# Router of a mixture-of-experts layer: high and low weight parts in one stationary matrix

## The diff under test

The router weights' high part fills all 100 columns of one stationary matrix; the low part of the 20 real columns is then written over its columns 32 to 51. One pass with the high part of the tokens and one with the low part give, in PSUM rows 0 to 19, the products with the high weights, and in rows 32 to 51 those with the low weights; the product of the two low parts, which was left out before, is now in the sum. VectorE takes rows 0 to 19 out with the bias and ScalarE rows 32 to 51, per 256 tokens; each is transposed, and VectorE adds the two. Each router call has a PSUM bank of its own. On ScalarE the order in a pair becomes norm, split, norm, split, and on VectorE product, split, product, split, where the two norms or products came before the two splits.

```diff
-        rpadS = hi_lo(region("rpad_split", RP + 64 * KB, 8 * KB, F32R), 0, KD, 100)
-        lgT = work[0:NR, 3 * D:4 * D]
+        rstack = region("rpad_split", RP + 64 * KB, KD * 100, F32R).rearrange("p (k r) -> p k r", k=KD)
+        lgT = work[0:64, 3 * D:4 * D]
...
-            a(rpadS[0], rpad, ACT.Copy).then_inc(pad_hi, 1)
+            a(rstack, rpad, ACT.Copy).then_inc(pad_hi, 1)
             for i in range(0, NT + 2, 2):
                 if i < NT:
                     wait_evac(act, TIDX["w_mo", 3, i // 2])
-                    for q in range(2):
+                for q in range(2):
+                    if i < NT:
                         norm_rstd(i + q, x1, hn[:, i + q, :])
-                if i:
-                    for q in range(i - 2, i):
-                        act.wait_ge(h_trans, JF + q + 1)
+                    if i:
+                        act.wait_ge(h_trans, JF + i + q - 1)
                         for z in range(2):
-                            a(hS[0][:, HALF * z:HALF * (z + 1), q * P:(q + 1) * P],
-                              psum[:, 4 + 2 * (q % 2) + z, :].rearrange("p (k s) -> p k s", k=HALF),
+                            a(hS[0][:, HALF * z:HALF * (z + 1), (i + q - 2) * P:(i + q - 1) * P],
+                              psum[:, 4 + 2 * q + z, :].rearrange("p (k s) -> p k s", k=HALF),
                               ACT.Copy).then_inc(hi_part, 1)
+            for q in range(NQR):
+                act.wait_ge(rt_pe, q + 1)
+                a(lgT[32:32 + NR, 2 * q * P:2 * (q + 1) * P], psum[32:32 + NR, q, 0:2 * P], ACT.Copy).then_inc(lgT_lo, 1)
...
-            v.tensor_tensor(rpadS[1], rpad, rpadS[0].bitcast(F32), ALU.subtract).then_inc(pad_lo, 1)
+            v.tensor_tensor(rstack[:, :, 32:32 + NR], rpad[:, :, 0:NR], rstack[:, :, 0:NR].bitcast(F32),
+                            ALU.subtract).then_inc(pad_lo, 1)
...
-                    for q in range(2):
+                for q in range(2):
+                    if i < NT:
                         dve.wait_ge(rs_done, JF + i + q + 1)
                         v.scalar_tensor_tensor(hn[:, i + q, :], x1[:, i + q, :], rstd[:, i + q:i + q + 1], gffn,
                                                ALU.mult, ALU.mult).then_inc(h_made, 1)
-                if i:
-                    for q in range(i - 2, i):
+                    if i:
                         for z in range(2):
...
-            for hf in range(NH2):
-                dve.wait_ge(rt_pe, hf + 1)
-                v.tensor_scalar(lgT[:, hf * BANK:(hf + 1) * BANK], psum[0:NR, hf, :], rbias[:], None,
+            for q in range(NQR):
+                dve.wait_ge(rt_pe, q + 1)
+                v.tensor_scalar(lgT[0:NR, 2 * q * P:2 * (q + 1) * P], psum[0:NR, q, 0:2 * P], rbias[:], None,
                                 ALU.add).then_inc(lgT_done, 1)
-            dve.wait_ge(rt_pe, NH2 + 1)
-            link(v.tensor_copy(lg, psum[:, 2, 0:NT * NR].rearrange("p (t r) -> p t r", t=NT)))
+            dve.wait_ge(rt_pe, NQR + 1)
+            link(v.tensor_copy(lg, psum[:, 4, 0:NT * NR].rearrange("p (t r) -> p t r", t=NT)))
+            link(v.tensor_tensor(lg, lg, psum[:, 6, 0:NT * NR].rearrange("p (t r) -> p t r", t=NT), ALU.add))
...
             def router(q):
+                o = psum[0:100, q, 0:2 * P]
                 pe.wait_ge(hT_part, 2 * (JF + 2 * (q + 1)))
-                last = product(psum[0:100, q // 2, (q % 2) * 2 * P:(q % 2 + 1) * 2 * P], lambda z, k: rpadS[z][:, k, :],
-                               lambda z, k: hS[z][:, k, 2 * q * P:2 * (q + 1) * P], KD)
-                if q % 2:
-                    last.then_inc(rt_pe, 1)
+                for k in range(KD):
+                    for z in range(2):
+                        last = te.matmul(o, rstack[:, k, :], hS[z][:, k, 2 * q * P:2 * (q + 1) * P],
+                                         start=(k == 0 and z == 0), stop=(k == KD - 1 and z == 1))
+                last.then_inc(rt_pe, 1)
...
             for i in range(NT):
-                pe.wait_ge(lgT_done, i // HALF + 1)
-                last = te.transpose(psum[:, 2, i * NR:(i + 1) * NR], lgT[:, i * P:(i + 1) * P], ident[0:NR, 0:NR])
+                pe.wait_ge(lgT_done, i // 2 + 1)
+                pe.wait_ge(lgT_lo, i // 2 + 1)
+                for at in (0, 32):
+                    last = te.transpose(psum[:, 4 + at // 16, i * NR:(i + 1) * NR], lgT[at:at + NR, i * P:(i + 1) * P],
+                                        ident[at:at + NR, at:at + NR])
```

More of the change, by code:

```diff
@@ L279, in hybrid_layer @@
         gate_scaled = sem("gate_scaled")
-        wpad_in, lgT_done = sem("wpad_in"), sem("lgT_done")
+        wpad_in, lgT_done, lgT_lo = sem("wpad_in"), sem("lgT_done"), sem("lgT_lo")
+        NQR = NT // 2
         sc_ready, mx_done, p_done, pn_done, pt_ready, pt_done = (
@@ L903, in _ @@
             act.sem_inc(y_evac, 1)
-            act.wait_ge(rt_pe, NH2)
+            act.wait_ge(rt_pe, NQR)
             for q in range(2):
@@ L1324, in _ @@
                                                ALU.mult, ALU.mult).then_inc(h_made, 1)
-                if i:
-                    for q in range(i - 2, i):
+                    if i:
                         for z in range(2):
-                            sl = (slice(None), slice(HALF * z, HALF * (z + 1)), slice(q * P, (q + 1) * P))
-                            dve.wait_ge(hi_part, 2 * (JF + q) + z + 1)
-                            v.tensor_tensor(hS[1][sl], psum[:, 4 + 2 * (q % 2) + z, :].rearrange("p (k s) -> p k s", k=HALF),
+                            sl = (slice(None), slice(HALF * z, HALF * (z + 1)), slice((i + q - 2) * P, (i + q - 1) * P))
+                            dve.wait_ge(hi_part, 2 * (JF + i + q - 2) + z + 1)
+                            v.tensor_tensor(hS[1][sl], psum[:, 4 + 2 * q + z, :].rearrange("p (k s) -> p k s", k=HALF),
                                             hS[0][sl].bitcast(F32), ALU.subtract).then_inc(hT_part, 1)
-            for hf in range(NH2):
-                dve.wait_ge(rt_pe, hf + 1)
-                v.tensor_scalar(lgT[:, hf * BANK:(hf + 1) * BANK], psum[0:NR, hf, :], rbias[:], None,
+            for q in range(NQR):
+                dve.wait_ge(rt_pe, q + 1)
+                v.tensor_scalar(lgT[0:NR, 2 * q * P:2 * (q + 1) * P], psum[0:NR, q, 0:2 * P], rbias[:], None,
                                 ALU.add).then_inc(lgT_done, 1)
-            dve.wait_ge(rt_pe, NH2 + 1)
-            link(v.tensor_copy(lg, psum[:, 2, 0:NT * NR].rearrange("p (t r) -> p t r", t=NT)))
+            dve.wait_ge(rt_pe, NQR + 1)
+            link(v.tensor_copy(lg, psum[:, 4, 0:NT * NR].rearrange("p (t r) -> p t r", t=NT)))
+            link(v.tensor_tensor(lg, lg, psum[:, 6, 0:NT * NR].rearrange("p (t r) -> p t r", t=NT), ALU.add))
             def over4(col):
@@ L1368, in _ @@
             v.tensor_tensor(M, re["A1"], re["A2"], ALU.add).then_inc(rt_dve, 1)
-            dve.wait_ge(rt_pe, NH2 + 2)
+            dve.wait_ge(rt_pe, NQR + 2)
             flat = re["pos"].rearrange("p t g e -> p t (g e)")
```

## The program it belongs to

```python
h = rmsnorm(x, ln_ffn[l])            # 1024 tokens x 1024
t = h.reshape(-1, D)
p_g = softmax(t @ w_rg + b_rg)                              # 4 group logits
onehot_g = one_hot(argmax(p_g), N_GROUPS)
e_logits = (t @ w_re + b_re).reshape(n_tok, 4, 4)           # 16 expert logits
e_sel = einsum('nge,ng->ne', e_logits, onehot_g)
top_w, top_i = top_k(softmax(e_sel), 2)
...
y = y + einsum('nef,efd->nd', silu(a) * u * gate[:, g, :, None], w_e2[g])
```

## The kernel as it stood

| | before |
|---|---|
| time, median of three | 1537.4 us |
| profiled execution: time, span | 1538.02 us, 1536.3 us |
| mean granted TensorE clock | 0.964 |
| TensorE busy | 1412.6 us (92%) |
| VectorE, ScalarE busy | 733.3 us (48%), 636.2 us (41%) |
| chain that ended last | PE 83%, DVE 7%, issue 4%, ACT 4% |
| router matmuls | 96, median 0.28 us, 1012.5 to 1029.4 us |

### Its profile

How to read it: one execution, slowest core, us unless ns; L and a number is a source line. 1 busy time by engine, 2 the same in 40 slices (tenths; PEclk the granted TensorE clock), 3 DMA queues, 4 the chain that set the end, 5 groups by cost and what they waited for, 6 DMA issues and landing times.

```text
span 1536.3 us, 21471 instructions
## 1 busy us (share of the span) xinstructions
PE 1412.6 (92%) x8389; PEld 1207.3 (79%) x8390; DVE 733.3 (48%) x826; ACT 636.2 (41%) x955; POOL 174.7 (11%) x273
## 2 busy tenths in 40 slices
PE   5999999899988888999999888999999999999980
PEld 4789998688944447999887558998888888888870
DVE  6545406612055552327402422358564455885557
ACT  6223314211166662117322421245454544875553
POOL 2000012000044440000000000001111111221110
PEclk7999999999999999999999989999999999999995
DMA  4111100111000013214211010177786666997678
GB/s 146 55 55 55 30 26 1 55 55 55 1 1 0 1 54 139 83 33 160 72 39 30 0 41 28 70 265 277 263 330 232 218 218 224 383 398 263 241 280 328
DMA packets 95530, 200.06 MB, mean 130 GB/s; under 512 B 4252, under 2 KB 39192, under 8 KB 95464
## 3 DMA queue, kind: packets, MB, share of 16 engines
q1 hardware_dynamic: 87640, 171.49, 30.9%
q0 software_dynamic: 7824, 27.64, 4.8%
HBM read 173.43 MB, written 25.69 MB: 130 GB/s over the span
## 4 chain that ended last, share of the span: by engine, by line
PE 83%; DVE 7%; issue 4%; ACT 4%; POOL 1%; DMA 1%; SPq 0%; POOLq 0%; DVEq 0%; ACTq 0%
PE psum L1524 15%; PE psum L1525 14%; PE psum L1526 14%; PE psum L1860 9%; PE psum L1851 6%; PE psum L1853 6%; PE psum L1852 6%; PE psum L1775 2%; PE psum L1706 2%; PE psum L1833 1%; PE psum L1707 1%; PE psum L1511 1%; ACT work L858 1%; PE psum L1878 1%; PE psum L1716 1%
## 5 line engine op out<-in xcount | busy, mean ns | idle before, releaser
L1524 PE MATMUL psum<-w_split,act_split 128*128 128x256 f32 x896 | 256.5, 286 | 10.8 <-DVE act_split L1250 5.0
L1526 PE MATMUL psum<-w_split,act_split 128*128 128x256 f32 x896 | 255.4, 285 | 0.0
L1525 PE MATMUL psum<-w_split,act_split 128*128 128x256 f32 x896 | 255.4, 285 | 0.0
L1524 PEld LDWEIGHTS psum<-w_split,act_split 128*128 128x128 f32 x896 | 174.1, 194 | 12.8 <-DVE act_split L1250 5.9
L1851 PE MATMUL psum<-act_split,xT_split 128*128 128x256 f32 (+1 forms) x576 | 183.3, 318 | 0.4 <-DVE xT_split L1435 0.4
L1853 PE MATMUL psum<-act_split,xT_split 128*128 128x256 f32 (+1 forms) x576 | 183.4, 318 | 0.0
L1852 PE MATMUL psum<-act_split,xT_split 128*128 128x256 f32 (+1 forms) x576 | 183.4, 318 | 0.0
L1525 PEld LDWEIGHTS psum<-w_split,act_split 128*128 128x128 f32 x896 | 174.1, 194 | 0.1
L1526 PEld LDWEIGHTS psum<-w_split,act_split 128*128 128x128 f32 x896 | 173.9, 194 | 0.0
L1524 PE MATMUL psum<-act_split,w_split 128*128 128x512 f32 x384 | 152.0, 396 | 9.3 <-DVE w_split L991 9.3
L1525 PE MATMUL psum<-act_split,w_split 128*128 128x512 f32 x384 | 151.4, 394 | 0.0
(11 more groups left out here) (308 smaller groups left out, 2361.1 us busy)
## 6 DMA issues: line engine op xcount, KB each, us to landing
expert_raw_b<-in_w_e SPq DMA_DIRECT2D x64, 1024.0 KB, 8.4
expert_raw_a<-in_w_e SPq DMA_DIRECT2D x32, 1024.0 KB, 5.9
arena<-in_w_in SPq DMA_DIRECT2D x14, 1024.0 KB, 5.1
arena<-in_x SPq DMA_DIRECT2D x16, 512.0 KB, 6.8
arena<-expert_rows SPq DMA_DIRECT2D x16, 512.0 KB, 9.7
arena<-in_w_out SPq DMA_DIRECT2D x4, 1024.0 KB, 5.3
arena<-in_w_mk SPq DMA_DIRECT2D x4, 1024.0 KB, 5.2
arena<-in_w_mv SPq DMA_DIRECT2D x4, 1024.0 KB, 5.3
```

The lines of the kernel that those rows point to most:

```text
L1524: te.matmul(o, lhs(0, k), rhs(0, k), start=(k == 0), stop=False)
L1525: te.matmul(o, lhs(0, k), rhs(1, k), start=False, stop=False)
L1526: last = te.matmul(o, lhs(1, k), rhs(0, k), start=False, stop=(k == n - 1))
```

## Forecast, written ahead of the run

Bound by one serial stretch from the last output-projection tile to the first expert block: 4.4 us earlier at the router's end, less 0.5 and 0.3, nets 3.6; 1537.4 - 3.6 = 1533.8 us, range 1531.8 to 1536.4.

## Measured

The edit hardly moved the run time (-0.41%).

The changed kernel took 1530.66 us (median of six runs, 1529.21 to 1532.47) against 1536.95 us (median of six, 1535.79 to 1539.13). The ratio is 0.9959, with a 95% interval of 0.9946 to 0.9972: 6.3 us less, between 4.3 and 8.3.

What follows compares the result with a forecast made beforehand.

Steps and rivals of the forecast that it cites:

- The serial stretch carries its time to the end: Behind the router, placement, gather and expert blocks hang on this chain, so all 3.6 us saved reach the kernel's end.
- The alternated order (norm, split, norm, split) frees the seventh tile's transposes 1.6 us earlier: Before the second router call: the fifth tile's low part starts near 1014.8, the seventh tile's transposes near 1016.1, not 1017.74.
- The slow clock moves forward with them, and the second router call stays mostly at 0.21 us a matmul: Second router call: the slow span shifts along with the earlier transposes, so the call's fewer matmuls save 0.9 us net.
- The third and fourth router call save 0.95 us each: Last two router calls: each drops 8 matmuls at 0.12 us; the last still ends 1.9 us after the eighth tile's low part.
- Sixteen logit transposes for eight cost 0.5 us, the addition 0.3: After the last router call: twelve transposes take 1.3 us where evacuation and gap took 0.8; VectorE's 128x160 addition about 0.32.
- The way to a slower kernel, a clock low through the whole router: Router calls, logit transposes and 48 fillers stay at low clock, ending 2.0 us later, at 1539.4 us; slower had chance 0.05.

## Afterwards

### Why the prediction had the direction right and the size wrong

The changed kernel took 6.3 us less where 3.6 had been forecast. The main cause of the outcome is a shorter serial stretch between the last output projection and the choice of experts (from the last residual addition to the first reduction of the logits): 14.8 us in place of 20.3, in two profiles of each kernel, within 0.02 us. Of these 5.5 us, 2.4 belong to the stacked weights (two router passes for three), 1.6 to the earlier release of the seventh tile's transposes, and 1.6 to a clock that no longer falls.

- **The serial stretch carries its time to the end: right.** The prediction held that nothing behind it absorbs the gain. From the first reduction of the logits to the end the kernel before took 504.99 and 504.61 us, the changed one 504.42 and 504.49.
- **The alternated order (norm, split, norm, split) frees the seventh tile's transposes 1.6 us earlier: right.** Measured 1.60 us. A split that had stood behind both norm products of the next pair stands behind the first alone. With the new order alone, and the three router passes kept, the kernel took 1533.82 us against 1537.27.
- **The slow clock moves forward with them, and the second router call stays mostly at 0.21 us a matmul: wrong, and the step that failed.** I took the slow span for a fixed part of the stretch. It was the answer to TensorE's own wait of 2.17 us ahead of these transposes. The alternated order starts them earlier and so cuts that wait: 1.50 us in the changed kernel, and none of its router matmuls was slow. With 16 filler transposes in the wait of the kernel before, and nothing else changed, the slow matmuls went and the stretch lost 1.55 us. With the stacked weights alone, in the old order, the wait grew to 3.10 us and the slow matmuls stayed. The piece from the seventh to the eighth tile's transposes was to save 0.9 us and saved 2.49: 0.94 for the passes, 1.55 for the clock.
- **The third and fourth router call save 0.95 us each: too much, by 0.4 us.** They saved 1.47 us together. The third call became shorter than the split of the eighth tile (0.61 us on ScalarE, then 1.30 on VectorE), so the last call starts only when that ends. Its 16 matmuls took 2.16 us on the chain after that wait, where I had put 1.9; the second call's 16, which followed other work without a wait, took 1.87.
- **Sixteen logit transposes for eight cost 0.5 us, the addition 0.3: too much.** I had 0.8 us lost for the two together, and 0.05 was. From the end of the router to the first reduction it took 1.66 us after and 1.61 before. I had divided 0.42 us by four transposes, but those waited for their operand, and the figure holds the latency of one besides the steps between them. TensorE's weight loads show the pace of the twelve that don't wait: twelve loads in 0.45 us. They end while VectorE evacuates the last 256 tokens, and that evacuation is 0.48 us for the 0.75 us of 512 tokens, which pays for the addition of 0.32 us.
- **The way to a slower kernel, a clock low through the whole router: did not come.** It rested on less TensorE work beside the same waits. The stacked weights in the old order are just that, and their slow span was over by the eighth tile's transposes; that kernel took 1534.07 us against 1537.27.

The weight loads of those twelve transposes in the changed kernel, on the timeline of TensorE's loads:

```profile
1021.31 0.45 PEld L1817 LDWEIGHTS psum<-ident,work 20*128 20x128 f32 x12 [0.16 <-issue]
```

The Trainium skill, "TensorE: Matmul & The Clock Gate", section "Wait — 56ns, not 53.3ns?", says that start-to-start doesn't fall below about 25 ns however few columns a matmul has. These are 20-column matmuls with a load each, and the loads agree: eleven steps and one load of 0.136 us in 0.45 us are near 0.029 us a step, an estimate for the matmuls behind them.

The Trainium skill, on the same page, section "The HAM clock gate", says that the array's clock is half by default and that activity releases it, between 1.2 and 2.4 GHz. The granted clock here was 0.50 or 1.00, and the steps agree with the lower level: by the first-named section of the Trainium skill an estimate for 256 columns at 1.2 GHz is 256 / 1.2 = 213 ns, and the slow matmuls followed each other every 0.21 us. At 2.4 GHz that section's 2.5 ns on top gives an estimate of 109 ns; here the steps were 0.117 us, and the measurement decides.

What stays open: the medians differ by 6.3 us and the stretch by 5.5. The interval (4.3 to 8.3) holds both, and no run tells whether the remaining 0.8 us is real. Two things outside the stretch move a run by more than that: the clock from 15 to 30 us (1.2 to 3.0 us between profiles, whatever the kernel) and the slow clock in the placement of the tokens (some 1.2 us, below).

### What to carry to other kernels

Where a slow-clock span stands behind a wait, test whether the wait brings it: fill the wait and read the clock again. If it does, ask of each change whether it shortens or lengthens that wait, as the price of the span can come or go with it. Don't carry the length of a slow span to another kernel: the placement stage below had one of 3.4 or of 6.8 us behind the same wait. Where two norms, then two splits, feed another engine, let them alternate, so that the first split's reader isn't held by the second norm. Don't take the cost of one short instruction from a short chain piece, which has the latency of one in it: take it from the steps between starts.

### What the runs showed of the hardware that was not expected

After waits of 2.17 us (twice) and 3.10 us ahead of the seventh tile's transposes TensorE's granted clock fell to the lower of its two levels, 0.50, while it was busy again: 0.7 to 0.8 us after the end of the wait, and for 3.4 us. After waits of 0.43 to 1.50 us in the same place, five profiles, it did not. Filler transposes that compute nothing, in a wait of 2.17 us, took 1.55 us off the stretch from the last residual addition to the first reduction of the logits.

The placement of the tokens, behind the stretch, has the slow clock too, and there the wait doesn't tell its length. TensorE waits there for VectorE ahead of the 16 matmuls that sum the placement table, 1.96 us in the kernel before:

```profile
1045.04 2.93 PE L1823 MATMUL psum<-block_dest,place_hot 128*128 128x34 f32 x16 [1.96 <-DVE block_dest L1400]
```

and 1.97 us in the changed one:

```profile
1036.84 2.11 PE L1834 MATMUL psum<-block_dest,place_hot 128*128 128x34 f32 x16 [1.97 <-DVE block_dest L1406]
```

The wait was 1.96 to 1.99 us in all eight profiles, and the clock fell behind it in all eight. But in the kernel before it fell 0.8 us after the wait and stayed down for 6.8 us, in the changed one 3.0 us after it and for 3.4 us. By windows, before:

```profile
1044.00:1046.00 2.00, 0.96 (x8) 0.99 (x8) 1.97 (x4) 0.00 (x0) 0.00 (x0) 0.96 0.04 16
1050.00:1052.00 2.00, 2.00 (x11) 2.00 (x11) 2.00 (x2) 0.00 (x0) 0.31 (x1) 0.50 0.43 86
1052.00:1054.00 2.00, 2.00 (x17) 2.00 (x16) 2.00 (x1) 0.00 (x0) 0.00 (x0) 0.84 0.70 205
```

and after:

```profile
1038.00:1040.00 2.00, 2.00 (x18) 2.00 (x19) 0.97 (x7) 1.21 (x1) 0.00 (x0) 0.96 1.02 408
1040.00:1042.00 2.00, 2.00 (x12) 2.00 (x11) 1.73 (x3) 0.00 (x0) 1.04 (x1) 0.50 0.41 145
1042.00:1044.00 2.00, 2.00 (x14) 2.00 (x13) 2.00 (x2) 0.00 (x0) 0.00 (x0) 0.69 0.85 254
```

The longer slow span has its price on the chain. In the kernel before the chain goes through the 16 matmuls and the 36 filler transposes behind them, which then end too late for the first block:

```profile
1047.97 6.33 PE psum L1811 x36
```

In the changed one the fillers are done in time, and the chain goes through the gather of the rows:

```profile
1040.25 4.48 DMA arena<-normed_rows,slot_of
```

All eight profiles fall into two groups. With 6.8 us at the low clock (the kernel before twice, the one with the new order alone, the one with the stacked weights in the old order and the wait ahead of the seventh tile's transposes filled) it took 25.07 to 25.25 us from the first reduction to the split of the first block's rows; with 3.4 us (the changed kernel twice, the one with the stacked weights alone, the kernel before with that wait filled) 23.84 to 24.10. From that split to the end it took 479.5 to 480.4 us in the first group and 480.0 to 480.4 in the second, so on average some 0.9 us of the 1.2 reach the end. What sets the length of this slow span no run isolates: each kernel that was profiled twice repeated its own, but neither the new order, nor the stacked weights, nor the filler goes with one of the groups.
